# Late matrix products with the high and low halves of the activations side by side, in chunks of 272, 408 and 408 columns

## The diff under test

High and low halves of an activation chunk are stored next to each other (`xhl`, `mhl`, `ahl`: 1088 columns). The high weights stream over all 1088 columns in chunks of 272, 408 and 408 columns into three banks, the low weights over the first 544 in two chunks of 272, added to the first bank and to the first 272 columns of the second. The groups of the late stage use two triples of banks in turn (`b = 3 * (late_turn(q) % 2)`), the branch products `a` and `b` two banks of a triple with the old six matmuls. VectorE adds the parts in three operations (`sum_to`); the gates' sigmoid and the mixer's SiLU are then applied by ScalarE from SBUF instead of PSUM.

```diff
+        def triple(q):
+            b = 3 * (late_turn(q) % 2)
+            return ps[:, b, 0:NHALF], ps[:, b + 1, 0:LONG], ps[:, b + 2, 0:LONG]     # LONG = 3 * NHALF // 2
...
-                if q >= 4:
-                    pe.wait_ge(pair_free[q % 4], q // 4)
+                if turn(q) >= 1:
+                    pe.wait_ge(freed(q), turn(q))
...
+            def product_wide(key, unit_key, src, ready=None):
+                n = SPLIT[unit_key]
+                pe.wait_ge(wl_ready, since(layer, wl_ready, n + 1))
+                begin(key)
+                for k in range(KC):
+                    if ready is not None:
+                        pe.wait_ge(ready[0], since(layer, ready[0], ready[1] + k + 1))
+                    mm = wide(group(layer, key), n, k, src[:, k], k == 0, k == KC - 1)
+                return mm
+
+            def wide(q, n, k, x, first, last):
+                wh, wl, _ = split_weights(n)
+                flat = x.rearrange("p a n -> p (a n)")
+                one, two, three = triple(q)
+                hi, lo = wh[:, k * P:(k + 1) * P], wl[:, k * P:(k + 1) * P]
+                pe.matmul(one, hi, flat[:, 0:NHALF], start=first, stop=False)
+                pe.matmul(two, hi, flat[:, NHALF:NHALF + LONG], start=first, stop=False)
+                pe.matmul(three, hi, flat[:, NHALF + LONG:2 * N], start=first, stop=last)
+                pe.matmul(one, lo, flat[:, 0:NHALF], start=False, stop=last)
+                return pe.matmul(two[:, 0:NHALF], lo, flat[:, NHALF:N], start=False, stop=last)
...
-                product3(("ga", m), ("ga", m), xh, xl).then_inc(pair_done, 1)
-                product3(("gb", m), ("gb", m), xh, xl).then_inc(pair_done, 1)
+                product_wide(("ga", m), ("ga", m), xhl).then_inc(pair_done, 1)
+                product_wide(("gb", m), ("gb", m), xhl).then_inc(pair_done, 1)
...
-                        mm = passes(out, n, c, ah[:, k, :], al(k), k == 0, k == NFH - 1)
+                        mm = wide(group(layer, ("dn", f * KC + m)), n, c, ahl(k), k == 0, k == NFH - 1)
...
+            def sum_to(dst, key, plus=None):
+                q = group(layer, key)
+                dve.wait_ge(pair_done, q + 1)
+                two, three = triple(q)[1:]
+                if plus is None:
+                    link(dve.tensor_copy(halves(dst), pair(q)))
+                else:
+                    link(dve.tensor_tensor(halves(dst), halves(plus), pair(q), ALU.add))
+                h = LONG - NHALF
+                dve.tensor_tensor(dst[:, 0:h], dst[:, 0:h], two[:, NHALF:LONG], ALU.add)
+                return dve.tensor_tensor(dst[:, h:N], dst[:, h:N], three, ALU.add)
...
+                elif name in ("ga", "gb"):
+                    n = 0 if name == "ga" else 1
...
+                    sum_to(sg[:, n, :], key).then_inc(freed(group(layer, key)), 1)
+                    read_out(layer, dve, key)
+                    dve.sem_inc(sum_ready, 1)
...
                 elif name in ("out", "dn"):
-                    dve.tensor_tensor(halves(xT[:, c, :]), halves(xT[:, c, :]), out, ALU.add).then_inc(free, 1)
+                    sum_to(xT[:, c, :], key, xT[:, c, :]).then_inc(freed(group(layer, key)), 1)
...
+                elif name == "fg":
...
+                    sum_to(sg[:, m % 2, :], key).then_inc(freed(group(layer, key)), 1)
+                    read_out(layer, dve, key)
+                    dve.sem_inc(sum_ready, 1)
+                elif name == "fu":
+                    sum_to(tbuf[:, 1, :], key).then_inc(freed(group(layer, key)), 1)
+                    read_out(layer, dve, key)
+                    dve.wait_ge(sg_ready, since(layer, sg_ready, 2 * KC + m + 1))
+                    link(dve.tensor_tensor(tbuf[:, 0, :], tbuf[:, 1, :], sg[:, m % 2, :], ALU.mult))
+                    split(tbuf[:, 0, :], ahl(m % NFH)[:, 0, :], ahl(m % NFH)[:, 1, :], act_ready)
```

More of the change, by code:

```diff
@@ L104 @@
 assert NSA["raw"][0] - NSA["P"][0] >= 4 * UCOLS + 8 and MIX["km"][0] <= NSA["P"][0] and NSA["raw"][0] <= MIX["C"][0]
-XH_AT = KC * N
 HA_AT = 2 * KC * N
@@ L112 @@
 AH_AT = LATE["mh"][0]
[L113 to L116, removed]
+AHL_FIRST = (MIX_AT - HA_AT) // (2 * N)
+assert NSA["kT"][0] >= 4 * UCOLS and AH_AT + 2 * (NFH - AHL_FIRST) * N <= LATE["ml"][1]
+LATE_GROUPS = len(GROUPS) - ATTN_AT
+GROUP_COUNT = {"core": CORE_AT, "attention": ATTN_AT}
+LONG = 3 * NHALF // 2
 SLAB_W = max(MIX_AT + max(MIX_W, NSA_W), LATE_W + N)
-PER_LAYER = {"scales_landed": 16, "small_landed": 16, "raw_ready": 1, "page_arranged": 16, "sel_landed": 256,
+PER_LAYER = {"sum_ready": 2 * KC + NFF, "sg_ready": 2 * KC + NFF, "scales_landed": 16, "small_landed": 16, "raw_ready": 1, "page_arranged": 16, "sel_landed": 256,
              "win_landed": 16, "stored": 32, "cstored": 64, "history_ready": 1, "tm_used": 7, "w1_used": 8, "dn_used": 20,
@@ L165, in build_step @@
         xT = sb("xT", [P, KC, N])
-        hT = slab[:, 0:KC * N].rearrange("p (k n) -> p k n", k=KC)
+        hT = slab[:, 0:2 * KC * N].rearrange("p (k a n) -> p k a n", k=KC, a=2)[:, :, 1, :]
         haT = slab[:, HA_AT:HA_AT + MH * N].rearrange("p (k n) -> p k n", k=MH)
         hbT = slab[:, HA_AT + MH * N:MIX_AT].rearrange("p (k n) -> p k n", k=R)
[L169 to L175, removed]
+        xhl = at_slab("xhl", 0, [P, KC, 2, N])
+        xh, xl = xhl[:, :, 0, :], xhl[:, :, 1, :]
+        mhl = at_slab("mhl", LATE["mh"][0], [P, KC, 2, N])
+        mh, ml = mhl[:, :, 0, :], mhl[:, :, 1, :]
+        ahl_first = at_slab("ahl_first", HA_AT, [P, AHL_FIRST, 2, N])
+        ahl_rest = at_slab("ahl_rest", AH_AT, [P, NFH - AHL_FIRST, 2, N])
         late_w = at_slab("late_w", LATE["w"][0], [P, SRING, 2, UCOLS])
@@ L187, in split_weights, with ahl @@
             return hi[:, n % 2, :], lo[:, n % 2, :], 2
-        def al(k):
-            return al_first[:, k, :] if k < AL_FIRST else al_rest[:, k - AL_FIRST, :]
+        def ahl(k):
+            return ahl_first[:, k] if k < AHL_FIRST else ahl_rest[:, k - AHL_FIRST]
         ring = sb("ring", [P, RING, UCOLS])
@@ L295, in halves, with early_turn, turn, is_late @@
             return v.rearrange("p (a n) -> p a n", a=2)
+        def early_turn(q):
+            layer, n = divmod(q, len(GROUPS))
+            return layer * ATTN_AT + n
+        def turn(q):
+            return late_turn(q) // 2 if is_late(q) else early_turn(q) // 4
+        def is_late(q):
+            return q % len(GROUPS) >= ATTN_AT
+        def late_turn(q):
+            layer, n = divmod(q, len(GROUPS))
+            return layer * LATE_GROUPS + n - ATTN_AT
+        def triple(q):
+            b = 3 * (late_turn(q) % 2)
+            return ps[:, b, 0:NHALF], ps[:, b + 1, 0:LONG], ps[:, b + 2, 0:LONG]
         def pair(q, cols=NHALF, rows=P):
-            s = q % 4
+            if is_late(q):
+                b = 3 * (late_turn(q) % 2)
+                return ps[0:rows, b:b + 2, 0:cols]
+            s = early_turn(q) % 4
             return ps[0:rows, 2 * s:2 * s + 2, 0:cols]
@@ L315, in build_step @@
         pair_free = [sem(f"pair_free{s}") for s in range(4)]
+        late_free = [sem(f"late_free{s}") for s in range(2)]
+        sum_ready = sem("sum_ready")
+        sg_ready = sem("sg_ready")
         small_landed = sem("small_landed")
@@ L499, in evac_on_act, with freed @@
             return STEPS[k][0] is None or chunks_of(k)[0][0] != x
+        def freed(q):
+            return late_free[late_turn(q) % 2] if is_late(q) else pair_free[early_turn(q) % 4]
         def read_out(layer, eng, key):
             q = group(layer, key)
-            eng.wait_ge(pair_free[q % 4], q // 4 + 1)
+            eng.wait_ge(freed(q), turn(q) + 1)
         def unit_used(layer, n, eng):
@@ L699, in begin, with drained @@
                 q = group(layer, key)
-                if q >= 4:
-                    pe.wait_ge(pair_free[q % 4], q // 4)
+                if turn(q) >= 1:
+                    pe.wait_ge(freed(q), turn(q))
                 return pair(q)
-            def drained(q):
+            def drained(key):
+                q = layer * ATTN_AT + GROUP_COUNT[key]
                 for s in range(4):
@@ L771, in tensor_layer @@
                 pe.wait_ge(sq_used, since(layer, sq_used, 0))
+                for s in range(2):
+                    pe.wait_ge(late_free[s], (layer * LATE_GROUPS - s + 1) // 2)
             norm_sum(("n1", 0), None)
@@ L782, in tensor_layer @@
                 begin(("tm", i))
-                s = 2 * (q % 4)
+                s = 2 * (early_turn(q) % 4)
                 for k in range(KC):
@@ L817, in tensor_layer @@
             begin(("aw", 0))
-            s = 2 * (group(layer, ("aw", 0)) % 4)
+            s = 2 * (early_turn(group(layer, ("aw", 0))) % 4)
             aw = ps[:, s, 0:(TT + 1) * 2 * MH].rearrange("p (i a h) -> p i a h", i=TT + 1, a=2)
@@ L829, in tensor_layer @@
                 begin(("kw", i))
-                s = 2 * (group(layer, ("kw", i)) % 4)
+                s = 2 * (early_turn(group(layer, ("kw", i))) % 4)
```

(56 more changed lines are left out.)

## The program it belongs to

```python
h = rmsnorm(x, W['norm1_g'][l])
u, v, o, ig, fg, q, kv, ng, ga, gb = split_cols(h @ W['w_in'][l])
h_a = mlstm_branch(...)
h_b = nsa_fn(...)
merged = jax.nn.sigmoid(ga) * (h_a @ W['w_branch_a'][l]) + jax.nn.sigmoid(gb) * (h_b @ W['w_branch_b'][l])
x = x + merged.astype(x.dtype) @ W['w_out'][l]
g_ff, u_ff = jnp.split(rmsnorm(x, W['norm2_g'][l]) @ W['w_ffn_up'][l], 2, axis=-1)   # 2 x 2816 columns
x = x + (jax.nn.silu(g_ff) * u_ff) @ W['w_ffn_down'][l]
```

## The kernel as it stood

| what | value |
|---|---|
| median of 3 runs | 2229.65 us (2227.08 to 2234.66) |
| time of the profiled execution | 2225.27 us |
| its span | 2223.6 us |
| TensorE matmul busy | 2106.3 us (95%) |
| weight loads busy | 1826.1 us (82%) |
| VectorE busy | 934.0 us (42%) |
| ScalarE busy | 679.4 us (31%) |
| share of line 755 in the chain that ended last | 55% |
| mean granted TensorE clock | 0.94 |

### Profiler output for the unedited kernel

One profiled execution on the slowest core, in us unless ns is written; L12 is line 12 of the kernel. 1 busy time (PEld: TensorE's weight loads), 2 busy tenths in 40 slices (PEclk: granted clock), 3 DMA queues, 4 the chain that ended last, 5 costly groups with the idle time before them and its releaser, 6 DMA issues.

```text
span 2223.6 us, 33386 instructions
## 1 busy us (share of the span) xinstructions
PE 2106.3 (95%) x14028; PEld 1826.1 (82%) x14028; DVE 934.0 (42%) x1592; ACT 679.4 (31%) x1287; POOL 102.3 (5%) x144
## 2 busy tenths in 40 slices
PE   6989998999997999999989899999999979999997
PEld 5575794569997999999965758745799979999997
DVE  3144655643335333333332356656333453323334
ACT  2342235643223221222224323456422232212221
POOL 0012012000000000000000121110000000000000
PEclk9997897979998999999999879979799989999998
DMA  5211144002321333233213013520122322233211
GB/s 215 76 48 38 63 138 158 1 20 78 94 86 57 88 93 99 86 87 94 68 59 104 20 48 93 164 91 1 38 86 87 92 60 86 86 92 89 86 57 41
DMA packets 48102, 176.20 MB, mean 79 GB/s; under 512 B 6506, under 2 KB 6538, under 8 KB 47506
## 3 DMA queue, kind: packets, MB, share of 16 engines
q1 hardware_dynamic: 40754, 144.80, 21.3%
q0 software_dynamic: 7200, 29.27, 3.9%
HBM read 163.46 MB, written 14.71 MB: 80 GB/s over the span
## 4 chain that ended last, share of the span: by engine, by line
PE 87%; DVE 7%; ACT 3%; issue 1%; DMA 1%; POOLq 0%; POOL 0%; DVEq 0%; SPq 0%; ACTq 0%
PE ps L755 55%; PE ps L954 4%; PE ps L991 3%; PE ps L787 3%; PE ps L717 3%; PE ps L973 2%; PE ps L788 2%; PE ps L1051 2%; PE ps L856 1%; PE ps L870 1%; PE ps L1038 1%; DVE rstd L1582 1%; PE ps L890 1%; PE ps L871 1%; PE ps L845 1%
## 5 line engine op out<-in xcount | busy, mean ns | idle before, releaser
L755 PE MATMUL ps<-xh,late_w 128*128 128x272 f32 x3840 | 649.2, 290 | 17.9 <-DVE xl L1755 16.1
L755 PEld LDWEIGHTS ps<-xh,late_w 128*128 128x128 f32 x3840 | 547.1, 190 | 21.7 <-issue 17.3
L1420 DVE TENSOR_TENSOR late_w<-ring,late_w 128x1024 fp32r<-128x1024 f32 x196 | 240.2, 1226 | 735.4 <-ACT late_w L1150 735.4
L1150 ACT CAST late_w<-ring 128x1024 fp32r<-128x1024 f32 x196 | 205.4, 1048 | 830.3 <-PE ps L755 830.2
L755 PE MATMUL ps<-xl,late_w 128*128 128x272 f32 x1920 | 398.6, 289 | 0.0
L755 PEld LDWEIGHTS ps<-xl,late_w 128*128 128x128 f32 x1920 | 304.6, 190 | 0.0
L755 PE MATMUL ps<-ah,late_w 128*128 128x272 f32 x1408 | 234.7, 288 | 0.0
L755 PEld LDWEIGHTS ps<-ah,late_w 128*128 128x128 f32 x1408 | 198.7, 188 | 0.0
L1288 ACT ACTIVATE slab<-ps,stat 128x31 f32<-128x31 f32 (+5 forms) x204 | 84.5, 450 | 112.6 <-DVE stat L1650 112.6
L755 PE MATMUL ps<-mh,late_w 128*128 128x272 f32 x576 | 98.9, 288 | 0.0
L954 PE MATMUL ps<-slab 64*128 64x512 f32 (+2 forms) x192 | 91.3, 601 | 0.0
(11 more groups left out here) (298 smaller groups left out, 2905.5 us busy)
## 6 DMA issues: line engine op xcount, KB each, us to landing
ring<-in_W SPq DMA_DIRECT2D x262, 512.0 KB, 3.6
slab<-in_pages POOLq DMA_DIRECT2D x64, 128.0 KB, 2.6
slab<-in_c POOLq DMA_DIRECT2D x8, 512.0 KB, 3.8
out_sC<-slab POOLq DMA_DIRECT2D x8, 512.0 KB, 2.9
slab<-in_win POOLq DMA_DIRECT2D x2, 2048.0 KB, 7.9
out_oldwin<-in_cwin POOLq DMA_DIRECT2D x2, 2016.0 KB, 14.5
xT<-in_xT SPq DMA_DIRECT2D x8, 272.0 KB, 4.5
out_y<-slab SPq DMA_DIRECT2D x8, 272.0 KB, 2.1
```

Source lines behind the costliest of these rows:

```text
L755: mm = pe.matmul(out[:, a, :], w[:, k * P:(k + 1) * P], x[:, a * NHALF:(a + 1) * NHALF], start=start, stop=stop)
L1150: act.copy(hi, ring[:, u % RING, :]).then_inc(wh_ready, 1)
L1420: dve.tensor_tensor(lo, ring[:, u % RING, :], hi.bitcast(F32), ALU.subtract).then_inc(wl_ready, 1)
```

## Measured

The kernel now needs 0.9% more time.

The changed kernel takes 2251.14 us, median of 4 runs (2247.97 to 2251.78), against 2230.19 us of the kernel before in the same comparison: ratio 1.009, 95% interval 1.007 to 1.0109. It became slower by 21 us, where 21 us less were forecast.

The account below looks back on a forecast made before the run. The prediction took TensorE to bound the late stage; -45 us from fewer matmuls, +20 us of waits ahead of `b` and +4 us at norms and ends made -21 us, 2209 us, range 2196 to 2229.

Parts of the forecast that it names:

- The matmuls' price: Late-stage chunks on TensorE: five matmuls take 719 ns, 31 less than six, over 1440 chunks: -45 us.
- The wait ahead of `b`: Gate branches: with two triples, product `b` waits 1.25 us until `gb` is summed, 16 times: +20 us.
- No wait elsewhere: Late-stage groups other than `b`: a group of 5.75 us covers the 4 us of split and sum, adding nothing.
- The longer ends at the norms: Chains at the two norms and ends lengthen by about 1 us each: +4 us.
- The rival: Late-stage matmuls: 12 ns paid per matmul whatever its length, saving only 17 us, time 2237 us; chance of slower 0.13.

## Afterwards

### Why the prediction was wrong

The changed kernel lost 21 us where a gain of 21 was forecast. The main cause of the loss is that product `b` waits for the sum of `gb` before it can start, 18 us in all. It was forecast at 20. What was to outweigh it, 45 us from issuing fewer matmuls, came to about 5.

**The matmuls' price: wrong, and the step that failed.** The prediction said that a 272-column matmul takes 125 ns, not 113, because the weight load shows behind a short stream, so that a 408-column one would hide it and take 172 ns, the chunk 719 ns instead of 750, and 1440 chunks give 45 us. Measured, a 408-column matmul takes 183 to 190 ns in the kernel and 185.0 by itself, and the chunk 740 ns in most of the first layer's mixer and 753 in most of the second's. With weights of 32 columns instead of 128, a 272-column matmul by itself still took 126.6 ns. So fp32r matmuls of 272 to 512 columns had an extra 12 to 15 ns on average at every width, and the shorter load did not take it away. One matmul fewer saves at most one such piece, and when the others cost 14.7 instead of 12 it saves nothing. Put back to six matmuls of 272 columns, the changed kernel took 2262.9 us instead of 2251.1 (7.7 us of it in the late stages), and its chunk 753 ns: five matmuls saved 0 to 13 ns a chunk and not 31. From the late stages of the traces, 21.4 us longer with 26 us of new waits (18 ahead of `b`, 4.7 at `dn`, 3.3 at the norms), the saving is some 5 us in all, an estimate.

The inference went astray at its evidence. Matmuls of 4 columns do show the load: in the trace of the kernel before they start 111 to 112 ns apart. So did 136 columns by themselves: 110.8 ns for 57 ns of stream. The Trainium skill, page "TensorE: Matmul & The Clock Gate", section "LDWEIGHTS (loading the stationary operand)", puts a load at its columns over 1.2 GHz, for 128 columns an estimate of 107 ns; the 110.8 ns agree. But behind 272 columns, 113 ns of stream, the load was already hidden, as the run with weights of 32 columns shows. And the matmuls of 272 columns with hardly any visible extra, 229 ns apart for 227 ns of stream, were plain fp32 at half the streaming rate, not fp32r, so they differed in more than their length. The same page of the Trainium skill, section "Back-to-back issue gap", gives columns over 2.4 GHz plus 2.5 ns for an isolated matmul; the fp32r runs here, back to back, show 12 to 15 ns in its place, and the measurement decides.

**The wait ahead of `b`: right.** It was priced at 1.25 us, 16 times, 20 us, from the end of the low split and three VectorE operations of 0.72, 0.30 and 0.58 us (they add up to 1.60, where 1.65 was used). They took 0.72, 0.29 and 0.57; `a` and `b` together lost 1.13 us each time and the gates 18.3 us. With `b` in two banks of its own, and nothing else changed, the kernel took 2236.8 us instead of 2251.1, and the gates 292.9 us instead of 310.5 (292.2 before).

**No wait elsewhere: wrong.** The prediction said that outside of `b` a group of 5.75 us covers the 4 us of split and sum. In the last product of the mixer, `dn`, three groups in each layer still waited 0.3 to 1.05 us for the sum of the group two before them, 4.7 us in all, none of it in the kernel before. The sum stood in VectorE's order behind a split that could start only in the middle of the next group. No run moved the sum ahead of that split, so what this would give back is not shown.

**The longer ends at the norms: right.** Forecast 4 us, measured 3.3 (15.5 us before from the last products to the norm sums, 18.8 now).

**The rival.** The strongest way to the other side, 12 ns per matmul whatever its length with 2237 us, came nearer to the price that was measured and was given too little weight. Its saving of 17 us was still too large, as the extra per matmul grew in the mixed chunk in most of the kernel. With no saving its own sum, -0 + 20 + 4, gives 2254, near the 2251 measured; that is in part luck, as the 5 us that the matmuls saved and the 4.7 us of waits at `dn`, which it did not have, cancel.

Open: why fp32r matmuls pay the 12 to 15 ns, and why the same chunk runs at 740 ns in one stretch and at 753 in another. Work on VectorE is not needed for either, since both rhythms also appear while the other engines are idle. Another number type was not tried.

### What to carry to other kernels

Before a cost per matmul is put down to its weight load, look at matmuls of the same type and rate with another length; one at half rate proves nothing. When fewer PSUM slots are each read out by more VectorE operations, follow the shortest group in the order: here the 3 us of product `a` did not cover the 4 us chain of cast, split and sum that product `b` waited for, and two spare banks took that away. Follow long groups too where a weight unit ends inside one, as in `dn`. Count a saving in matmuls at what one matmul less has been measured to give.

### What the runs showed of the hardware

- After an fp32r matmul of 272 to 512 columns at granted clock 1.00 the next one started on average 12 to 15 ns later than its columns at 2.4 GHz account for (125.3 ns for 272, 185.0 for 408, 227.0 for 512), and weights of 32 columns did not shorten it (126.6 and 231.7).
- The same sequence of five matmuls ran at 740 ns for whole stretches and at 753 for others, with the same instructions and clock.
- With weights of 128 columns, fp32r matmuls of 136 columns were 110.8 ns apart, about twice their stream, and plain fp32 ones of 4 columns 111 to 112 ns.
- Between traces of kernels with the same early code, that part differed by up to 13 us (999.3 to 1012.3), along with the mean granted clock (0.940 to 0.931).
